# One decoder block on eight cores: the scan's turn back put on VectorE, one gate in f32, the first retrieval head in two parts, and the order of all steps written anew

## The diff under test

1. `unturn` is a step of VectorE (same six operations, same waits); GpSimd no longer has it.
2. Gate 3 has no `lo` steps, so it leaves `PARTED` and is one f32 product per 128 rows (`project_whole`); all other weights keep slots, parts and fill order.
3. `out_more` draws rows 4 and 5 of `out` 1 ahead of `hturn` 0. Head 0 has no `wq` and `score2`: `wq_first` 0 (first half of the first query) stands between `out` 1 and `hturn` 1, `wq_first` 1 after it, then the second halves `wqh` 0 and 1, and one score each, `sch` 0 and 1, copied alone; VectorE takes the first eight of each list as it comes, and `xe` stands after `sel` 0.
4. In every head the first index is computed straight into `idx` by one operation, ahead of the others.
5. All orders are new. What moves most: `mk` ahead of `v` 4, `k` 6 ahead of gate 0, block 5's split ahead of `k` 4's rotation on VectorE, block 6's behind `k` 5, `mtab` 0 and 1 ahead of gate 0's low halves, `etrig` ahead of `powers` (ScalarE), gate 3 behind `bu` 1, `g` behind `score`, `mix` ahead of `ascore` 1 and `ascore` 0 and 1 around `aturn` 0 on ScalarE.

```diff
...
-    ("k", 7), ("unturn", 0, 0), ("unturn", 0, 1), ("gate", 2), ("gm", 6), ("lo", ("gate", 3), 4, 4), ("uturn",), ("gm", 7), ("lo", "g", 4, 4),
-    ("lo", "g", 0, 4), ("carry",), ("scan", 0), ("v", 7), ("state", 6), ("bu", 0), ("q", 7), ("unturn", 1, 0), ("unturn", 1, 1), ("scan", 1),
-    ("gate", 3), ("bu", 1), ("g", 7), ("qkturn", 1), ("qkturn", 0), ("stateout",), ("ascore", 0), ("score",), ("dve", ("g", 7)),
...
-    ("lo", ("out", 1), 6, 2), ("out_half", 1), ("out", 0), ("out", 1), ("hturn", 0), ("hturn", 1), ("xe",), ("sel", 0), ("wq", 0), ("score2", 0),
...
+    ("v", 7), ("gm", 7), ("lo", "g", 0, 4), ("carry",), ("scan", 0), ("unturn", 0, 0), ("unturn", 0, 1), ("bu", 0), ("gate", 2), ("q", 7),
+    ("scan", 1), ("unturn", 1, 0), ("dve", ("score",)), ("bu", 1), ("gate", 3), ("qkturn", 1), ("qkturn", 0), ("stateout",), ("act", ("g", 7)),
+    ("ascore", 0), ("act", ("aturn", 0)), ("late",), ("act", ("mix",)), ("lo", ("gate", 4), 0, 4), ("lo", ("gate", 4), 4, 4), ("score",), ("g", 7),
+    ("ascore", 1), ("act", ("aturn", 1)), ("unturn", 1, 1), ("lo", ("gate", 5), 0, 4), ("lo", ("gate", 5), 4, 4), ("lo", ("out", 0), 2, 1),
...
+    ("gturn", 1), ("hnorm",), ("lo", ("out", 0), 6, 2), ("lo", ("out", 1), 4, 2), ("lo", ("out", 1), 6, 2), ("out_half", 1), ("out", 0),
+    ("out_more",), ("hturn", 0), ("out", 1), ("wq_first", 0), ("hturn", 1), ("sel", 0), ("xe",), ("wq_first", 1), ("wqh", 0), ("wqh", 1), ("sch", 0),
+    ("sch", 1), ("wq", 1), ("score2", 1), ("wq", 2), ("score2", 2), ("wq", 3), ("score2", 3), ("act", ("sel", 0)), ("wq", 4), ("score2", 4),
...
@@ -180,11 +181,11 @@
 
 
 MAIN_READER = {"u": "act", "v": "act", "k": "dve", "q": "dve", "g": "dve", "mk": "dve", "mv": "act", "gate": "act",
-               "br": "dve", "out": "dve", "wq": "act"}
+               "br": "dve", "out": "dve", "wq": "act", "wqh": "act"}
 
 MISC_READER = {"bturn": "dve", "lturn": "act", "memrow": "dve", "uturn": "act", "gm": "dve", "qkturn": "act",
                "score": "dve", "mix": "dve", "rturn": "dve", "ascore": "act", "aturn": "act", "amix": "dve", "mturn": "dve",
-               "y": "dve", "yturn": "act", "glu": "dve", "gturn": "dve", "hturn": "dve", "score2": "act"}
+               "y": "dve", "yturn": "act", "glu": "dve", "gturn": "dve", "hturn": "dve", "score2": "act", "sch": "act"}
 
 
 class Ring:
@@ -220,7 +221,7 @@
         return self.parts(("bu", s[1]) if s[0] == "scan" else s, readers)
 
 
-MAIN = Ring(MAIN_READER, lambda n, s: s[1] % 2 if s[0] == "wq" else n % 4)
+MAIN = Ring(MAIN_READER, lambda n, s: s[1] % 2 if s[0] in ("wq", "wqh") else n % 4)
 MISC = Ring(MISC_READER, lambda n, s: n % 3)
 SPLIT_NO = {s: n for n, s in enumerate([s for s in program("dve") if s[0] == "split"])}
 
@@ -638,23 +639,6 @@
                 c, sn = half_heads(rot[0][:, :]), half_heads(rot[1][:, :])
                 pool.tensor_tensor(dst[:, :, 0, :], c[:, :, 0, :], sn[:, :, 1, :], ALU.subtract)
                 pool.tensor_tensor(dst[:, :, 1, :], sn[:, :, 0, :], c[:, :, 1, :], ALU.add).then_inc(done, 1)
-            elif k == "unturn":
-
-                _, ct, half = s
-                c, sn = (etab[:, i, 4 * ct:4 * ct + 4, :].rearrange("p a b -> p (a b)") for i in range(2))
-                wr, wi = ws[:, ct, 0, :], ws[:, ct, 1, :]
-                t0, t1, t2 = (t[:, :] for t in scan_tmp)
-                if half == 0:
-                    pool.wait_ge(scanned, ct + 1)
-                    if ct:
-                        pool.wait_ge(x_ready, ct)
-                    pool.tensor_tensor(t0, wr, c, ALU.mult)
-                    pool.tensor_tensor(t1, wi, sn, ALU.mult)
-                    link(pool.tensor_tensor(t2, wr, sn, ALU.mult))
-                else:
-                    pool.tensor_tensor(wr, t0, t1, ALU.subtract)
-                    link(pool.tensor_tensor(wi, wi, c, ALU.mult))
-                    pool.tensor_tensor(wi, wi, t2, ALU.add).then_inc(x_ready, 1)
             elif k == "skip":
                 pool.wait_ge(d_in, 16)
                 read_out(pool, ("u", OWN))
@@ -898,9 +882,16 @@
                 act.activation(junk[:, 0, :], h[:, :], ACT.Square, accum_out=one(H_SS)).then_inc(hsq_done, 1)
             elif k == "wq":
                 if s[1] >= 2:
-                    by_pe(act, ("score2", s[1] - 2))
+                    by_pe(act, ("score2", s[1] - 2) if s[1] > 2 else ("sch", 1))
                 by_pe(act, s)
                 act.activation(q_t[s[1] % 2][:, :, :].rearrange("p a b -> p (a b)"), bank(s)[:, 0:SW], ACT.Copy).then_inc(main_out["act"], 1)
+            elif k == "wqh":
+                by_pe(act, s)
+                act.activation(q_t[0][:, s[1], :], bank(s)[:, 0:P], ACT.Copy).then_inc(main_out["act"], 1)
+            elif k == "sch":
+                act.wait_ge(hrs_done, 1)
+                by_pe(act, s)
+                act.activation(s_sb[:, s[1], :], bank(s)[:, 0:P], ACT.Copy, scale=one(H_RS)).then_inc(misc_out["act"], 1)
             elif k == "score2":
                 act.wait_ge(hrs_done, 1)
                 by_pe(act, s)
@@ -1179,10 +1170,14 @@
                     read_out(pe, ("gturn", 0))
                 for kd in range(KD // 2):
                     pe.matmul(ps, mer_t[:, kd, 1, :], wparts[unit][:, kd, :, 1], start=False, stop=False)
+            elif k == "out_more":
+                for kd in range(4, 6):
+                    parts_done(pe, ("out", 1), kd)
+                    three(bank(("out", 1)), lambda i: mer_t[:, kd, i, :], lambda i: wparts[("out", 1)][:, kd, :, 1 - i], False, False)
             elif k == "out":
                 if s[1] == 0:
                     read_out(pe, ("gturn", 1))
-                for kd in range(KD // 2, KD):
+                for kd in range(4 if s[1] == 0 else 6, KD):
                     parts_done(pe, s, kd)
                     mm = three(bank(s), lambda i: mer_t[:, kd, i, :], lambda i: wparts[s][:, kd, :, 1 - i], False, kd == KD - 1)
                 mm.then_inc(main_full, 1)
@@ -1202,6 +1197,24 @@
                         mm = pe.matmul(tile(ps, i), wf[("wq", hd // 2)][:, kd, at:at + P], h_t[:, kd, :], start=kd == 0 and i == 0,
                                        stop=kd == KD - 1, skip_group_check=True)
                 mm.then_inc(main_full, 1)
+            elif k == "wq_first":
+                ps = free(("wqh", s[1]))
+                read_out(pe, ("hturn", 0))
+                fill_done(pe, ("wq", 0), 0)
+                for kd in range(KD // 2):
+                    pe.matmul(tile(ps, 0), tile(wf[("wq", 0)][:, kd, :], s[1]), h_t[:, kd, :], start=kd == 0, stop=False)
+            elif k == "wqh":
+                ps = bank(s)
+                read_out(pe, ("hturn", 1))
+                fill_done(pe, ("wq", 0), 1)
+                for kd in range(KD // 2, KD):
+                    mm = pe.matmul(tile(ps, 0), tile(wf[("wq", 0)][:, kd, :], s[1]), h_t[:, kd, :], start=False, stop=kd == KD - 1)
+                mm.then_inc(main_full, 1)
+            elif k == "sch":
+                ps = free(s)
+                read_out(pe, ("wqh", s[1]))
+                pe.wait_ge(keys_in, 16)
+                pe.matmul(tile(ps, 0), q_t[0][:, s[1], :], keys[:, s[1], :], start=True, stop=True).then_inc(misc_full, 1)
             elif k == "score2":
                 ps = free(s)
                 read_out(pe, ("wq", s[1]))
@@ -1493,6 +1506,23 @@
                                                       pr[:, cols], 0.0, ALU.mult, ALU.add)
                 last.then_inc(scanned, 1)
                 dve.wait_ge(scanned, ct + 1)
+            elif k == "unturn":
+
+                _, ct, half = s
+                c, sn = (etab[:, i, 4 * ct:4 * ct + 4, :].rearrange("p a b -> p (a b)") for i in range(2))
+                wr, wi = ws[:, ct, 0, :], ws[:, ct, 1, :]
+                t0, t1, t2 = (t[:, :] for t in scan_tmp)
+                if half == 0:
+                    dve.wait_ge(scanned, ct + 1)
+                    if ct:
+                        dve.wait_ge(x_ready, ct)
+                    tt(t0, wr, c, ALU.mult)
+                    tt(t1, wi, sn, ALU.mult)
+                    link(tt(t2, wr, sn, ALU.mult))
+                else:
+                    tt(wr, t0, t1, ALU.subtract)
+                    link(tt(wi, wi, c, ALU.mult))
+                    tt(wi, wi, t2, ALU.add).then_inc(x_ready, 1)
             elif k == "g":
                 by_pe(dve, s)
                 dve.wait_ge(tanh_g, 1)
@@ -1593,24 +1623,27 @@
             elif k == "sel":
 
                 hd = s[1]
-                read_out(dve, ("score2", hd))
+                keys = [s_sb[:, 2 * hd + r, :] for r in range(2)]
                 if hd:
+                    read_out(dve, ("score2", hd))
                     dve.wait_ge(exp_done, hd)
-                keys = [s_sb[:, 2 * hd + r, :] for r in range(2)]
-                first8(keys, top, topi, range(2))
+                    first8(keys, top, topi, range(2))
+                else:
+                    for r in range(2):
```

(32 more changed lines are left out.)

33 lines of the change are left out of this document (10 added, 23 removed), and 10 rows, old and new, of the table STEPS.

## The computation

```
n = RMSNorm(h);  z = n @ W_in        # q, k, v, g (512 each), S5 input u (256), memory query (256), three gates (1024 each)
R = retention(rope(q), rope(k), v)   # 4 heads of 128, chunks of 128, state decayed from chunk to chunk; head norm, times silu(g)
S = s5(u)                            # complex diagonal scan over time, 1024 states; Re(C x) + D u, gelu, GLU
M = attention(q_m, mem)              # 4 heads, 256 memory tokens
merged = sig(g_R)*(R @ P_R) + sig(g_S)*(S @ P_S) + sig(g_M)*(M @ P_M);   h += merged @ W_out
h += PEER(RMSNorm(h))                # 8 heads: two top-16 lists over 128 keys each, top 16 of their sums = 16 experts
                                     # out = sum_k softmax_k * gelu(x . u_k) * v_k, rows of 16384 experts
y = RMSNorm(h)
```

## Where the time went without the edit

| | |
|---|---|
| runs of the kernel before | 684.96, 685.09, 686.84 us; median 685.09 |
| profiled execution, its own time | 684.08 us |
| its span on the slowest core | 682.3 us (the eight cores 674.5 to 682.3) |
| granted TensorE clock, cores | 0.887 to 0.904 of full |
| busy: TensorE, weight loads | 531.8 us (78%), 275.9 us (40%) |
| busy: VectorE, ScalarE, GpSimd | 452.5 (66%), 170.0 (25%), 225.8 us (33%) |
| DMA | 191.4 MB, mean 280 GB/s; 134.2 MB of it in the gathers |

### Its profile

The page is one execution under the profiler, slowest core; times in us unless marked ns, Lnnn a source line. Parts: engine busy times, 40 slices in busy tenths (PEclk is TensorE's granted clock), DMA queues, the critical chain, the costliest instruction groups (busy, mean ns, idle before and its releaser), DMA issues.

```text
span 682.3 us, 6399 instructions; the slowest of 8 cores (674.5 to 682.3 us)
## 1 busy us (share of the span) xinstructions
PE 531.8 (78%) x1998; PEld 275.9 (40%) x2018; DVE 452.5 (66%) x1113; ACT 170.0 (25%) x395; POOL 225.8 (33%) x204
## 2 busy tenths in 40 slices
PE   2999999999977999885975775766786776757765
PEld 0466566455455648852422232322332323223322
DVE  3889915999998577349477477476377386485434
ACT  4676452012032102241112022021021021021112
POOL 0137431200288002332533432332332342433310
PEclk9999989999988799997977876796776787887898
DMA  8996115559977274999999999999999999999993
GB/s 226 324 298 229 62 32 149 221 167 326 340 277 247 101 263 165 277 341 333 338 333 330 339 330 332 333 336 333 333 336 337 333 337 333 333 334 335 333 329 161
DMA packets 31137, 191.37 MB, mean 280 GB/s; under 512 B 3584, under 2 KB 3840, under 8 KB 9984
## 3 DMA queue, kind: packets, MB, share of 16 engines
q0 software_dynamic: 18432, 134.23, 58.3%
q1 hardware_dynamic: 11664, 55.03, 24.1%
q10 hardware_dynamic: 1008, 1.71, 1.1%
HBM read 190.43 MB, written 0.52 MB: 280 GB/s over the span
## 4 chain that ended last, share of the span: by engine, by line
DMA 31%; PE 29%; DVE 25%; issue 7%; POOL 4%; ACT 3%; SPq 0%; POOLq 0%; DVEq 0%; ACTq 0%
DMA rows<-in_experts,idx 25%; PE main L1004 11%; PE main L1202 4%; PE main L944 3%; PE main L943 3%; DVE junk L1656 3%; PE main L945 3%; DMA x_turned<-in_x_turned 2%; DMA wf_gate<-in_units 2%; DMA stage<-in_split_units 1%; DVE match L1642 1%; DVE match L1643 1%; DVE x_split L1292 1%; DVE chosen L1644 1%; PE misc L1138 1%
## 5 line engine op out<-in xcount | busy, mean ns | idle before, releaser
L1004 PE MATMUL main<-rows,diag 128*128 128x512 f32 x508 | 267.3, 690 | 109.9 <-ACT diag L715 109.9
L1656 DVE CUSTOM_DVE_ANT_0 junk<-rows,x_expert 128x1024 f32<-128x1024 f32 x128 | 154.3, 1226 | 128.2 <-DMA rows<-in_experts,idx 127.9
L685 POOL DMA_INDIRECT rows<-in_experts,idx x128 | 139.3, 1089 | 252.2 <-PE main L1004 194.9
L1004 PEld LDWEIGHTS main<-rows,diag 128*128 128x128 f32 x508 | 110.5, 222 | 266.8 <-issue 135.7
L943 PE MATMUL main<-w,x_split 128*128 128x512 bf16 (+1 forms) x183 | 64.9, 354 | 15.9 <-DVE w L1296 12.9
L917 ACT ACTIVATE gel<-hid 128x4 f32<-128x4 f32 (+2 forms) x37 | 7.6, 205 | 250.8 <-DVE hid L1656 250.8
L944 PE MATMUL main<-w,x_split 128*128 128x512 bf16 (+1 forms) x191 | 67.7, 354 | 0.5
L945 PE MATMUL main<-w,x_split 128*128 128x512 bf16 (+1 forms) x191 | 67.7, 354 | 0.1
L715 ACT ACTIVATE diag<-con,fac 128x128 f32<-128x128 f32 x127 | 41.0, 390 | 8.3 <-DVE fac L1258 8.1
L1301 DVE TENSOR_TENSOR wf_gate<-wf_gate 128x2048 bf16<-128x2048 f32 x12 | 32.2, 2699 | 8.2 <-DMA wf_gate<-in_units 8.2
L943 PEld LDWEIGHTS main<-w,x_split 128*128 128x128 bf16 x192 | 19.1, 100 | 32.4 <-issue 13.2
(11 more groups left out here) (364 smaller groups left out, 711.5 us busy)
## 6 DMA issues: line engine op xcount, KB each, us to landing
wf_gate<-in_units SPq DMA_DIRECT2D x12, 1024.0 KB, 11.4
wf_wq<-in_units SPq DMA_DIRECT2D x8, 1024.0 KB, 9.5
x_rows<-in_x_rows SPq DMA_DIRECT2D x8, 512.0 KB, 12.5
wf_br<-in_units SPq DMA_DIRECT2D x4, 1024.0 KB, 13.3
wf_out<-in_units SPq DMA_DIRECT2D x4, 1024.0 KB, 10.7
stage<-in_split_units SPq DMA_DIRECT2D x12, 256.0 KB, 11.0
more_stage<-in_split_units SPq DMA_DIRECT2D x12, 256.0 KB, 10.4
x_turned<-in_x_turned SPq DMA_DIRECT2D x5, 512.0 KB, 13.7
```

The lines of the kernel that those rows point to most:

```text
L685: pool.indirect_dma_start(buf[n % NBUF][:, :], None, ins["experts"], bass.IndirectOffsetOnAxis(idx[:, n:n + 1], 0)).then_inc(got[n % NBUF] ...
L1004: mm = pe.matmul(sum_ps[j][:, :], diag[:, n % 8, :], buf[n % NBUF][:, D + j * HALF:D + (j + 1) * HALF], start=False, stop=n == SLOTS - 2)
L1656: dve.tensor_tensor_reduce(junk[:, n % 2, :], buf[n % NBUF][:, 0:D], xe[:, :], 1.0, 0.0, ALU.mult, ALU.add, hid[:, n:n + 1]).then_inc(dott ...
```

## Expected

The end was taken as the start of the DMA-bound expert gathers plus a constant, with TensorE setting the time before. Terms summed to -18.7 us: 684.1 to 665.4, plus 1.0 for the median, 666.4; range 660 to 678.

## Measured

The edit saved 1.6% of the run time.

The kernel after takes 673.7 us (median of 4 runs, 673.2 to 674.5) where the kernel before took 685.0 on the same chip (median of four): ratio 0.9844, 95% interval 0.9821 to 0.9867, 11.4 us faster. Now and then a single execution of any of these kernels comes out in a slower state, with a lower clock on one die (705.2 us beside 666 to 670 in one group), and such executions are left out of the ratios. The forecast was 666.4 with a range from 660 to 678. The profiled execution took 673.8 us, its slowest core (3) has a span of 672.0; in the kernel before it was core 6 with 682.3. Sign and range hold; 7 of the 18.7 us are missing, and the third gather has moved by 11.5 us, less than the 14 that the prediction had set as its own limit. So one of its steps must be wrong.

What follows compares the result with a forecast made beforehand.

Steps and rivals of the forecast that it cites:

- `mk` ahead of `v` 4, block 5: Early TensorE order: `mk` and `v` 4 cover the split of block 5, ending its wait and low clock; -4.6 us.
- waits of gate 0: TensorE's waits on gate 0's weights go, with `k` 6 ahead and `mtab` steps filling VectorE's wait; -1.8 us.
- gate 3 in f32: TensorE takes 6.9 us against 5.4 for gate 3, while VectorE loses two low halves of 2.7 us; +1.5 us.
- q rotated at once: GpSimd's queue is empty of the first turn back, so TensorE no longer waits for q's rotation; -2.4 us.
- `mix` waits for `ascore` 0: ScalarE's tanh of `g` goes ahead of the exponentials of `ascore` 0, whose bank `mix` needs; new wait, +1.0 us.
- waits of gates 4 and 5: Between 200 and 206 us, TensorE's waits on these weights go because VectorE just keeps up; -2.1 us.
- wait on `ret`: Before `rturn`, TensorE's wait goes because GpSimd's root no longer queues behind the scan's turn back; -2.9 us.
- `rturn`, `y`, branch products at full clock: The low clock goes with the gap before them: `y` -3.4, `rturn` -0.5, branch products -2.0 us.
- head 0 in two parts: After `out`, the third gather, from which the stream is whole, comes earlier; -1.5 us, between 0 and -2.4.
- first rival: From 126 to 208 us VectorE is late and TensorE waits 4 to 8 us; gain only -11, 674 us; chance 0.17.
- lost early gain: ScalarE's longer list holds lturn and block 6, losing 6.4 us again; gain -12.3, 673 us; chance 0.12.
- lower clock in dense stretches: From 103 us to the end of `out`, TensorE gets the gather stage's clock: +29 us, 695 us; chance 0.05.

Runs made afterwards that it cites:

- the hold: Kernel after, with VectorE waiting for GpSimd's root before the second low half of gate 5: 661.2 us, ratio 0.9744; again 660.0 us, ratio 0.9737.

## Review

### Why the prediction was right and where it was wrong

Forecast and measured, profiled executions, core 6 before against core 3 after:

| step | forecast | measured |
|---|---|---|
| `mk` ahead of `v` 4, block 5 | -4.6 | -4.1 at the end of `mv`, with a new wait of 0.5 for block 4's split and 0.4 gained by 54 us (the first product comes 1.7 earlier) |
| waits of gate 0 | -1.8 | -1.8 (end of gate 0 and `k` 6: 130.0 to 124.1, 5.9 in all) |
| gate 3 in f32 | 6.9 us for 5.4 | 7.0 |
| q rotated at once | -2.4 | wait gone |
| `mix` waits for `ascore` 0 | +1.0 | +0.8 |
| waits of gates 4 and 5 | -2.1 | gone |
| all up to the end of gate 5 | -8.4 | -10.3 (214.0 to 203.7) |
| wait on `ret` | -2.9 | +0.1 |
| `rturn`, `y`, branch products at full clock | -5.9 | +0.7 (from `rturn` to the end of `out`: 36.4 us before, 37.1 after, of which 0.4 is `hturn` 0, now inside it) |
| head 0 in two parts | -1.5 | -2.0 (third gather 14.4 us behind `out`, was 16.4) |

**The step that failed** is the sentence "Afterwards GpSimd does the root when the squares are there, and the scan is whole by VectorE some 10 us before `y`". It is right about when the root begins and when the scan is whole, and wrong about what the root takes. It put the late root down to the queue alone, though its own had the other half: 6.2 and 6.6 us for operations that take 1.3, beside the weights' low halves. That price was charged to the turn, which left GpSimd, and not to the root, which stayed and moved among those halves. On this step hung 8.8 us of the sum; the runs have +0.8 in their place, and the hold gives 5 to 7 of them back. Its ratio would make 0.9737 x 685.0 = 667.0 us, next to the forecast's 666.4, but that closeness is partly luck: 2.4 us that the forecast did not count (below, and head 0) fill what the hold does not give back.

**Right by its reason:** that the end is the start of the gather stream plus a constant (third gather -11.5, time -11.4, the stage at 0.99 and 333 GB/s as before); that the half clock is the hole's doing in the main (eight of eight cores with the hole, two or three of eight without it); and that gate 3 in f32 pays for VectorE's new work: the experiment has it 5.1 us ahead of the halves, net of the 1.5 it costs TensorE. The sum had credited 2.1 before that cost; the rest comes of q's rotation, which in that experiment stands behind the halves.

**Better than forecast by 1.9 us** up to gate 5. Up to the end of gate 0 and `k` 6 it is 0.5 worse, -5.9 for -6.4. Behind them it is 2.4 better, -4.4 for -2.0, and 1.5 of that is a slow stretch right behind the wait for q's rotation that I had not counted: four products of the memory attention took 1.91 us there and the next eight 1.73, at a clock of 0.50 and 0.57; without the wait they take 1.03 and 1.13. Another 0.3 is a wait for `carry_sum` that is gone. The rest, 0.6, is in pieces too small to name.

**Side figures.** The prediction sets 5.8 us of net relief of VectorE against its first rival; its own terms give 66.2 - 58.3 = 7.9, and 5.8 is the work that is added. Nor did VectorE get that light: it is busy 63.2 of the 69 us from 120 to 189, a stretch of the same length though not of quite the same work, where 58.3 was forecast; the cover held all the same. The first turn on GpSimd took 8.5 us and not 8.7. None of these is a term of the sum.

**The rivals.** Neither a late VectorE nor a lost early gain came; the time of 674 that they gave is nearly what was measured, by another road. No lower clock in dense stretches: 1.00 from 120 to 190 us on all eight cores, with TensorE busy 68.8 to 69.9 of 70. The Trainium skill (TensorE: Matmul & The Clock Gate, the note on the peak-current limiter) has 13/16 once three cores of a die run dense products; this stretch disagrees, as that from 60 us did.

**The turn itself** was over-rated: 2.0 us in the kernel after, which is not clear of noise, and 3.6 alone in the kernel before, since each time the root or the score came late in another way. The Trainium skill (GPSIMD Engine Reference, Engine selection) has about twice VectorE's time for a two-input elementwise operation on GpSimd; undisturbed that agrees, 1.28 against 0.69 us. Beside the low halves the rows have 6.2 and 7.5.

The fastest version tried is the kernel after with the hold: 0.974 of the kernel before, 0.989 of the kernel after.
